# A new order of neighbourhood attention and mixers, unread products in TensorE's waits, loads given out slot by slot, and ends cut into halves and quarters

**Profiler page.** The page is one execution under the profiler, slowest core; times in us unless marked ns, Lnnn a source line. Parts: engine busy times, 40 slices in busy tenths (PEclk is TensorE's granted clock), DMA queues, the critical chain, the costliest instruction groups (busy, mean ns, idle before and its releaser), DMA issues.

```text
span 1425.7 us, 15744 instructions
## 1 busy us (share of the span) xinstructions
PE 1033.5 (72%) x6768; PEld 557.3 (39%) x6768; DVE 473.7 (33%) x884; ACT 285.6 (20%) x492; POOL 55.9 (4%) x78
## 2 busy tenths in 40 slices
PE   7999998899977887665655656556666565655656
PEld 6977885699966852111111111111111111111113
DVE  5877777777877230110101101011011010110103
ACT  6436565544344310000000000000000000000001
POOL 0006200000000000000000000000000000000000
PEclk9999999899999989777888878887688888878878
DMA  9654169244530799999999999999999999999995
GB/s 383 249 224 175 66 260 369 94 152 165 190 119 1 291 404 428 429 428 429 429 428 429 428 429 430 428 430 429 428 429 429 428 429 428 430 428 429 429 430 237
DMA packets 36622, 487.29 MB, mean 342 GB/s; under 512 B 4200, under 2 KB 5897, under 8 KB 6729
## 3 DMA queue, kind: packets, MB, share of 16 engines
q1 hardware_dynamic: 35720, 484.71, 81.3%
q10 hardware_dynamic: 832, 1.57, 0.3%
HBM read 485.22 MB, written 1.05 MB: 341 GB/s over the span
## 4 chain that ended last, share of the span: by engine, by line
DMA 51%; PE 33%; DVE 9%; ACT 3%; issue 2%; POOL 1%; DVEq 0%; SPq 0%; ACTq 0%
DMA ring<-in_expert_w 37%; PE ps L272 32%; DMA few<-in_expert_w 7%; DMA late<-in_expert_w 6%; DVE xT L1678 2%; ACT ring_r L320 1%; DMA ring<-in_pieces 1%; DVE ring_r L326 1%; DVE ring L576 1%; POOL hT L760 0%; DVE U L1650 0%; DVE V L1650 0%; POOL hT L762 0%; PE ps L1688 0%; ACT hT L1365 0%
## 5 line engine op out<-in xcount | busy, mean ns | idle before, releaser
L272 PE MATMUL ps<-late_r,ring_r 128*128 128x256 f32 x832 | 155.3, 287 | 12.5 <-DVE hT_r L485 10.6
L272 PE MATMUL ps<-ring,G 128*32 128x512 f32 x608 | 106.5, 838 | 76.0 <-DMA ring<-in_expert_w 76.0
L272 PE MATMUL ps<-ring,hT 128*32 128x512 f32 x608 | 103.6, 817 | 76.8 <-DMA ring<-in_expert_w 76.8
L272 PEld LDWEIGHTS ps<-late_r,ring_r 128*128 128x128 f32 x832 | 131.2, 192 | 16.4 <-DVE ring_r L340 10.6
L272 PE MATMUL ps<-hT_r,ring_r 128*128 128x256 f32 x400 | 113.1, 283 | 0.0
L326 DVE TENSOR_TENSOR ring_r<-ring,ring_r 128x2048 fp32r<-128x2048 f32 (+1 forms) x44 | 98.7, 2277 | 32.8 <-ACT ring_r L320 32.7
L272 PE MATMUL ps<-U_r,ring_r 128*128 128x256 f32 x480 | 107.8, 284 | 0.4 <-DVE hT_r L493 0.3
L272 PE MATMUL ps<-late,U 128*128 128x256 f32 (+2 forms) x402 | 84.4, 473 | 17.7 <-DVE xT L1678 9.3
L272 PE MATMUL ps<-late,G 128*32 128x512 f32 (+1 forms) x352 | 62.9, 782 | 36.7 <-DMA late<-in_expert_w 36.7
L320 ACT ACTIVATE ring_r<-ring 128x2048 fp32r<-128x2048 f32 (+1 forms) x44 | 81.6, 1894 | 7.3 <-DMA ring<-in_pieces 4.6
L272 PEld LDWEIGHTS ps<-ring,G 128*32 128x32 f32 x608 | 19.7, 133 | 162.2 <-DMA ring<-in_expert_w 125.3
(11 more groups left out here) (326 smaller groups left out, 1258.8 us busy)
## 6 DMA issues: line engine op xcount, KB each, us to landing
ring<-in_expert_w SPq DMA_DIRECT2D x116, 2048.0 KB, 45.7
late<-in_expert_w SPq DMA_DIRECT2D x57, 2048.0 KB, 45.4
ring<-in_pieces SPq DMA_DIRECT2D x20, 2048.0 KB, 8.7
few<-in_expert_w SPq DMA_DIRECT2D x19, 2048.0 KB, 46.0
ring<-in_wmodt SPq DMA_DIRECT2D x8, 2048.0 KB, 8.2
ring<-in_wmodk SPq DMA_DIRECT2D x4, 2048.0 KB, 8.9
ring<-in_pieces SPq DMA_DIRECT2D x2, 1024.0 KB, 8.6
ring<-in_pieces SPq DMA_DIRECT2D x1, 1792.0 KB, 12.0
```

Source lines behind the costliest of these rows:

```text
L272: mm = lambda e, o, l, r, st, sp_=True, sk=False: e.matmul(o, l, r, start=st, stop=sp_, skip_group_check=sk)
```

**Old kernel.**

- median of 3 runs: 1427.36 us (1426.22 to 1428.79)
- profiled execution, its own time: 1427.64 us
- span in the trace: 1425.7 us
- granted TensorE clock, mean: 0.875
- TensorE busy: 1033.5 us (72%)
- VectorE busy: 473.7 us (33%)
- ScalarE busy: 285.6 us (20%)
- GpSimd busy: 55.9 us (4%)
- DMA read: 485.22 MB, 341 GB/s over the span
- chain that ended last: DMA 51%, TensorE 33%, VectorE 9%, ScalarE 3%

**Task.**

```python
def stick_breaking_layer(x, norm_g, w_in, w_out): ...    # layer 0: 16 heads of 64
def mla_layer(x, ...): ...                              # layer 1: latent attention, 8 heads, causal softmax
def neighbourhood_attention(q, k, v, k_ctx, v_ctx, rpb): ...
...
def expert_choice_ffn(h, w_router, w1, w3, w2):
    B, L, _ = h.shape
    cap = EC_CAPACITY * L // N_EXPERTS              # 32 tokens for each of 16 experts
    aff = jax.nn.softmax((h @ w_router).astype(jnp.float32), axis=-1)
    gate, idx = lax.top_k(jnp.swapaxes(aff, 1, 2), cap)
    b_idx = jnp.arange(B)[:, None, None]
    xe = h[b_idx, idx]
    a = jnp.einsum('becd,edf->becf', xe, w1)
    u = jnp.einsum('becd,edf->becf', xe, w3)
    y = jnp.einsum('becf,efd->becd', jax.nn.silu(a) * u, w2)
    y = y * gate[..., None].astype(y.dtype)
    return jnp.zeros_like(h).at[b_idx, idx].add(y)
...
# second block, its only layer (256 tokens, width 1024):
        def head_groups(attn, hy_in, cf_in):
            hy = hyena_mixer(hy_in, ...)            # two long convolutions, 256 channels
            cf = conformer_conv(cf_in, ...)         # 31 taps, layer norm, silu, 256 channels
            return jnp.concatenate([attn, hy, cf], axis=-1) @ w_out[l]
        h = modulate(rmsnorm(x, norm1_g[l]), sh1, sc1)
        q, k, v, hy_in, cf_in = jnp.split(h @ w_in[l], splits, axis=-1)
        ...
        attn = neighbourhood_attention(heads(q), heads(k), heads(v), heads(kc), heads(vc), na_rpb[l])
        x = x + g1 * head_groups(attn, hy_in, cf_in)
        h2 = modulate(rmsnorm(x, norm2_g[l]), sh2, sc2)
        x = x + g2 * expert_choice_ffn(h2, router_w[l], expert_w1[l], expert_w3[l], expert_w2[l])
    return rmsnorm(x, final_norm_g)
```

**Modification.**

- Neighbourhood attention: ScalarE's copies of transposes come ahead of its weight splits; four conv_lo (chunks 41 to 44) go from VectorE to GpSimd; layer norm, Hyena product and gate stand at other steps; the last transposes and the router's bias (router_b) come ahead of the first half projections, and these take their chunks in another order.
- pe_idle puts products that nobody reads on TensorE (a count for each place): ahead of the first projection, in latent attention, in neighbourhood attention, and between the steps of the choice of tokens.
- The four late slots are given out singly, each when its own tile has been read for the last time, where one wait for all of them stood before.
- The first weights and the first tokens are loaded and split in quarters instead of halves.
- The last piece of the last expert is loaded and multiplied in two halves, and its scatter and sums of squares are laid between the last products.

```diff
@@ -325,19 +325,31 @@
         e.tensor_tensor(r_(w), w, r_(h), ALU.subtract).then_inc(s["w_lo"], 1)
-    w0h = lambda u, i: view((u, 0))[:, 4 * i:4 * i + 4, :]
+    w0h = lambda u, i: view((u, 0))[:, 2 * i:2 * i + 2, :]
     def conv_hi0(e, i):
-        if i:
+        if i == 3:
             wait_landed(e, ("W", 0))
         else:
-            e.wait_ge(s["ld_w0"], 16)
+            e.wait_ge(s[f"ld_w{i}"], 16)
         e.activation(r_(w0h("H", i)), w0h("W", i), ACT.Copy).then_inc(s["w0_hi"], 1)
...
         e.wait_ge(s["w0_hi"], i + 1)
         e.tensor_tensor(r_(w0h("W", i)), w0h("W", i), r_(w0h("H", i)), ALU.subtract).then_inc(s["w0_lo"], 1)
+    def pe_idle(e, n, b=5):
+        for _ in range(n):
+            mm(e, bank[b][:, 256:384], c_("ident"), c_("nones"), True, True, True)
+    def pe_idle0(e, n):
+        e.wait_ge(s["pad"], 1)
+        for _ in range(n):
+            mm(e, bank[3][:, :], identb, b16[:, :], True, True, True)
...
@@ -1015,14 +1027,19 @@
     def pe_k_tr(e):
+        e.wait_ge(s["gate_r"], 6)
+        pe_idle(e, 3, 3)
         for t in range(2):
             e.wait_ge(s["kt_d"], t + 1)
...
                 k = e.transpose(bank[TURN[(22 + t) % 3]][:, n * 128:(n + 1) * 128], krb[t][:, n * 128:(n + 1) * 128], c_("ident"))
             k.then_inc(s["tr_p"], 1)
+        pe_idle(e, 6, 3)
         e.wait_ge(s["kt_d"], 4)
         for hp in range(4):
+            if hp == 1:
+                pe_idle(e, 5, 3)
             wait_turn(e, 24 + hp)
             for n in range(4):
...
@@ -1390,9 +1409,10 @@
     def pe_na_o(e, i):
         hp, t = i // 2, i % 2
-        e.wait_ge(s["na_tc"], 2 * i + 2)
         if t == 0 and hp:
             e.wait_ge(s["na_u"], hp)
+        pe_idle(e, (0, 0, 0, 0, 2, 3, 0, 0)[i])
+        e.wait_ge(s["na_tc"], 2 * i + 2)
         for j in range(4):
             for u in (2 * i, 2 * i + 1):
...
@@ -1575,25 +1595,29 @@
     rowv = lambda w_: w_.rearrange("(p c) n -> p c n", p=128)
-    first_free = [USE[("W", 21)] % NSLOT, USE[("H", 21)] % NSLOT, 6, 7, 8, 9] + [USE[(k, p)] % NSLOT for p in (22, 23) for k in "WH"]
+    first_free = [USE[("W", 21)] % NSLOT, USE[("H", 21)] % NSLOT, 7, 8, 6, 9] + [USE[(k, p)] % NSLOT for p in (22, 23) for k in "WH"]
     moe_slot = lambda q: first_free[q % NMOE]
     moe_landed = lambda q: (SLOT_LOADS[moe_slot(q)] if moe_slot(q) < NSLOT else 0) + 16 * (q // NMOE + 1)
     def moe_view(q):
-        c = 2 if q % 12 < 8 else 4 if q < 180 else 16
-        return slots[moe_slot(q)][:, 0:SLOT].rearrange("p (c n) -> p c n", c=c)
+        c = 2 if q % 12 < 8 and q < 180 + 8 else 4 if q < 180 else 16
+        return slots[moe_slot(q)][:, 0:SLOT if q < 191 else SLOT // 2].rearrange("p (c n) -> p c n", c=c)
     def sp_expert(e, q):
-        ex, j = q // 12, q % 12
+        ex, j = min(q // 12, 15), min(q % 12, 11) if q < 192 else 12
         if q >= NMOE:
             e.wait_ge(s["me_pc"], q - NMOE + 1)
...
             e.wait_ge(s["proj"], LAST[21])
         elif q == 2:
-            e.wait_ge(s["na_o"], 8)
-            e.wait_ge(s["na_u"], 4)
+            e.wait_ge(s["hy_m"], 10)
+            e.wait_ge(s["na_s"], 4)
+        elif q == 3:
             e.wait_ge(s["hy_g"], 8)
             e.wait_ge(s["cf_m"], 12)
+        elif q == 4:
+            e.wait_ge(s["na_s"], 8)
+        elif q == 5:
             e.wait_ge(s["rt_p"], 1)
         elif q == 6:
...
@@ -1602,7 +1626,10 @@
             src = (W1, W3)[j // 4][ex, j % 4]
         else:
-            src = W2[ex, j - 8].rearrange("p (c n) -> p c n", c=4 if ex < 15 else 16)
+            src = W2[ex, min(j, 11) - 8]
+            if q >= 191:
+                src = src.rearrange("p n -> (p n)").rearrange("(i p n) -> i p n", i=2, p=128)[q - 191]
+            src = src.rearrange("p (c n) -> p c n", c=4 if ex < 15 else 16)
         e.dma_start(moe_view(q), src).then_inc(slot_sem[moe_slot(q)], 16)
...
@@ -1661,13 +1688,17 @@
             e.wait_ge(s["me_y0"], ex + 1)
             e.wait_ge(s["me_y1"], ex + 1)
-        if ex == 15:
+        if ex == 15 and i < 3:
             e.wait_ge(s[("me_y0", "me_y1")[i % 2]], 16 + i // 2)
         if i >= 2 and ex < 15:
...
             if ex == 15 and c >= 4:
                 e.wait_ge(s["me_sc"], 120 + c - 3)
+            if ex == 15 and c >= 6:
+                if c == 7:
+                    pe_expert_out(e, 15, 4)
+                e.wait_ge(s[("me_y1", "me_y0")[c % 2]], 17 + c % 2)
             k = mm(e, sc_bank(ex, c), ysb[:, c * 128:(c + 1) * 128], sg[ex % 2], True)
             if ex == 15 or c % 2:
...
@@ -1722,9 +1753,10 @@
         else:
             if j >= 2:
-                e.wait_ge(s[("me_y0", "me_y1")[j % 2]], 16)
+                e.wait_ge(s[("me_y0", "me_y1")[j % 2]], 14 + j // 2 + 1)
+            n = W.shape[2]
             for r in range(16):
-                k = mm(e, bank[4 + j % 2][32 * (r % 4):32 * (r % 4) + 32, 0:T], ht[ex % 2][:, r * 32:(r + 1) * 32],
+                k = mm(e, bank[4 + j % 2][32 * (r % 4):32 * (r % 4) + 32, 0:n], ht[ex % 2][:, r * 32:(r + 1) * 32],
                        W[:, r, :], r < 4, r >= 12, True)
         k.then_inc(s["me_pc"], 1)
...
@@ -1734,7 +1766,8 @@
         else:
             e.wait_ge(s["me_pc"], 12 * ex + 9 + j)
-            o, y = ysb[:, j * T:(j + 1) * T], bank[4 + j % 2][:, 0:T]
+            a, n = (j * T, T) if j < 3 else (3 * T + 128 * (j - 3), 128)
+            o, y = ysb[:, a:a + n], bank[4 + j % 2][:, 0:n]
         if ex:
             e.wait_ge(s["me_sp"], 4 * ex)
...
@@ -1796,9 +1829,9 @@
         loads = [u for u in STREAM if u[0] != "H"]
         e.dma_start(PC[:, :], I["cols"]).then_inc(s["ld_pc"], 16)
-        src0 = I["pieces"][0:2048 * 128].rearrange("(i p c n) -> i p c n", i=2, p=128, c=4)
-        e.dma_start(w0h("W", 0), src0[0]).then_inc(s["ld_w0"], 16)
-        e.dma_start(w0h("W", 1), src0[1]).then_inc(slot_sem[0], 16)
+        src0 = I["pieces"][0:2048 * 128].rearrange("(i p c n) -> i p c n", i=4, p=128, c=2)
+        for i in range(4):
+            e.dma_start(w0h("W", i), src0[i]).then_inc(s[f"ld_w{i}"] if i < 3 else slot_sem[0], 16)
         e.dma_start(CC[:, 0:128], I["consts"][:, 0:128]).then_inc(s["ld_ones"], 16)
         issue(loads[1])
...
@@ -1903,10 +1937,16 @@
             if i < 8:
                 pe_ml_s(e, i)
+            if i == 8:
+                e.wait_ge(s["mod_0"], 2)
+                pe_idle(e, 3)
             if 0 <= i - 2 < 8:
                 pe_ml_t(e, i - 2)
+            if i >= 9:
+                pe_idle(e, (4, 5)[i - 9])
             if 0 <= i - 3 < 8:
                 pe_ml_o(e, i - 3)
+        pe_idle(e, 4)
         pe_proj(e, 26, ready=("sp_lo", lambda c: 8 + c + 1), **XM)
         for g in range(27, 30):
...
@@ -1925,33 +1965,41 @@
             pe_proj(e, g, **X2)
         for i in range(11):
+            if i == 0:
+                pe_idle(e, 3)
             if i in (1, 5):
                 pe_hy_t(e, i // 4)
             if i == 2:
+                pe_idle(e, 0)
                 pe_hy_f(e, 0)
             if i == 4:
...
             if i == 6:
                 pe_hy_f(e, 1)
-            if i == 8:
-                pe_hy_i(e, 1)
+            if i in (1, 3):
+                pe_idle(e, {1: 5, 3: 3}[i])
             if i < 8:
                 pe_na_s(e, i)
...
                 pe_na_o(e, i - 3)
             if i == 9:
+                pe_na_t(e, 7)
+                pe_router_b(e)
                 e.wait_ge(s["na_e"], 14)
-                pe_proj(e, 45, ready=("sp_lo", lambda c: 16 + c - 3), cs=(4, 5, 6, 7), last=False, **XN)
+                pe_proj(e, 45, ready=("sp_lo", lambda c: (19, 20, 17, 18)[c - 4]), cs=(6, 7, 4, 5), last=False, **XN)
             if i == 10:
                 e.wait_ge(s["na_e"], 15)
-                pe_proj(e, 46, ready=("sp_lo", lambda c: 16 + c - 3), cs=(4, 5, 6, 7), last=False, **XN)
+                pe_proj(e, 46, cs=(4, 5, 6, 7), last=False, **XN)
             if i == 1:
                 pe_cf_mean(e)
             if i == 3:
                 pe_cf_var(e)
-            if 0 <= i - 2 < 8:
+            if 0 <= i - 2 < 7:
                 pe_na_t(e, i - 2)
-        pe_router_b(e)
+            if i == 8:
+                e.wait_ge(s["hy_m"], 8)
+                pe_idle(e, 0, 6)
+                pe_hy_i(e, 1)
         for g in (45, 46):
             pe_proj(e, g, ready=("sp_lo", lambda c: 16 + c + 5), cs=(0, 1, 2, 3), first=False, **XN)
...
@@ -1966,8 +2014,10 @@
         pe_rms_all(e, 4)
         pe_tokens(e, (0, 1))
+        pe_idle(e, 6)
         pe_aff_tr(e)
         pe_tokens(e, (2, 3))
+        pe_idle(e, 20)
         pe_slot_tr(e)
         pe_gather(e, 0)
...
@@ -1985,12 +2035,13 @@
         pe_expert_out(e, 15, 1)
         pe_scatter(e, 15, 0)
+        pe_scatter(e, 15, 1)
+        pe_out_sum(e, 0)
         pe_expert_out(e, 15, 2)
-        pe_scatter(e, 15, 1)
+        pe_out_sum(e, 1)
         pe_scatter(e, 15, 2)
-        for i in range(3):
-            pe_out_sum(e, i)
         pe_expert_out(e, 15, 3)
+        pe_out_sum(e, 2)
```

(96 more changed lines are left out.)

**Predicted.** From the first expert's product on, the kernel is a 428 GB/s DMA stream, so its end moves with that product. Savings of 7 + 1 + 3 + 2 + 0.5 + 3 = 16.5 us give 1411 us, range 1402 to 1420 us.

**Effect.**

| | before | after |
|---|---|---|
| median | 1427.36 us | 1418.89 us (1416.74 to 1419.65) |
| span in the trace | 1425.7 us | 1417.8 us |
| granted clock, mean | 0.875 | 0.885 |
| VectorE busy | 473.7 us | 481.6 us |
| GpSimd busy | 55.9 us | 74.5 us |

A forecast was written before the change was run, and what follows sets the result against it.

The forecast's parts named there:

- 6 us had been forecast for the clock: Granted clock to be regained: 1 us in neighbourhood attention, 3 us in choice of tokens, 2 us in latent attention.
- 0.5 on the slots: Expert stream: four pieces start as soon as their own tile is free, closing a gap of about 0.5 us.
- The end moves with the first expert's product: Expert stream: 182 pieces behind the first product, at 512.43 us, take 892 us, provided ten pieces have landed by then.
- 7 us from the new order of neighbourhood attention and 1 us of clock there: Neighbourhood attention: weight splits leaving the chain save 7 us of about 11 us; unread products regain 1 us of clock.
- strongest counter-case: Slower GpSimd splits delay second filter product and output projection, unread products overrun their waits: 1432 us; chance of slower 0.04.
- 2 us in latent attention: Latent attention: 2 us counted, with the clock granted at 0.93 over 33 us.
- 3 us in the choice of tokens: Choice of tokens, 495 to 513 us, clock granted at 0.62: unread products bring back 3 us.
- The quartered first weights bring nearly nothing: Kernel start: quartered first weights gain nearly nothing, as the weights behind them come late all the same.
- 3 us behind the last landing: Kernel end, 18.1 us from 1407.63 us: work laid ahead of that landing and halved last product, copy, scatter save 3 us.

**Why the prediction had the direction right and the size wrong.**

**The main cause of the 8.5 us is TensorE's clock, brought back by the unread products.** Put alone into the kernel before, in latent attention and the choice of tokens only, they gave 1420.3 us (ratio 0.9948, interval 0.9933 to 0.9963), as much as the whole change (0.9953, 0.9938 to 0.9969): 6.9 us under the kernel before in the same runs, where 6 us had been forecast for the clock. By the traces 3.7 and 3.3 us of it came in these two stages, and 2.8 us in neighbourhood attention, which had no such product. In the changed kernel the clock rose from 0.62 to 1.00 in 495 to 513 us and from 0.89, 0.96 and 0.93 to 1.00 in three stretches of latent attention. Without them the changed kernel took 1429.3 us (1.0016), longer than the kernel before. All the rest of the change, gains and losses together, comes to nothing, where 10.5 of the forecast 16.5 us had been put on it (7 on the new order, 3 on the end, 0.5 on the slots).

**"The end moves with the first expert's product": right.** It moved from 512.43 to 504.23 us, 8.2 us, and the end by 7.9 us. In the eight kernels of this study, with first products between 494.3 and 516.7 us, what follows took 912.2 to 914.2 us. In the changed kernel all ten pieces had landed by then (7 GB/s from 500 to 505 us), and the stream from the first product up to the last expert's last input piece was 0.5 us shorter (880.5 to 880.0 us), as forecast; no run has the slots' change alone.

**"7 us from the new order of neighbourhood attention and 1 us of clock there": wrong, and the largest miss.** From the first scores to the choice of tokens the changed kernel saved 2.2 us. The step that failed said that splits moved to GpSimd leave VectorE's chain and cost nothing there. In the kernel before, four of ScalarE's splits and two of VectorE's stood in the chain that ended last, 11.8 us; in the changed kernel one of ScalarE's is left there, so the splits did leave it. But each GpSimd split of 4.5 us held one short VectorE instruction until it ended: four of 0.41 to 0.49 us took 4.4 to 4.8 us, 16.9 us of holding for 9.2 us of splits removed. Three of the four lay in the chain that ended last. TensorE's longest wait in the stage was now one of 4.1 us, for VectorE, and from 450 to 464 us the clock was granted at 0.76 as before, so the forecast 1 us of clock didn't come. With the splits back on VectorE, all else kept, the kernel took 1412.3 us (0.9899) and the stage was 7.2 us shorter; with them on GpSimd in the kernel before, 1428.9 us (1.0022, interval 1.0012 to 1.0032), slightly slower than without the move. With each GpSimd split cut in eight the kernel took 1408.8 us (0.9871) and the stage was 10.5 us shorter: 18.4 us under the kernel before in the same runs. That is near the forecast 16.5 us in sum only: the stage gave 12.7 us against before, where 8 us had been forecast. With short instructions the order and the engine were sound, and the length of GpSimd's single instruction undid them. The forecast had named GpSimd's slowness as its strongest counter-case, but for the wrong reason: it thought of what waits for the split, not of what runs beside it.

The Trainium skill, SBUF — State Buffer, section "Who interferes with whom", says that only the port pair shared by VectorE and GpSimd causes contention, "and it's an exclusive lock". The traces agree: 4.75 instead of 0.42 us beside a whole split, 0.96 us beside one cut in eight, and a reciprocal with one input untouched at 1.75 us. One input alone is no safeguard in the traces: a TENSOR_SCALAR with one tensor input took 4.74 instead of 0.41 us. The Trainium skill, GPSIMD Engine Reference, section 3.1, gives 2293 ns on VectorE and 4497 ns on GpSimd for a float32 addition of two tensors with 2048 elements in each partition; the rows have 2.29 and 4.52 us for the subtraction.

**"2 us in latent attention": too small.** The stretch from layer 0's attention to neighbourhood attention shrank by 4.2 us (286.9 to 282.7), and by 3.7 us with the unread products alone. The term was mis-sized because it was read from 282 to 315 us only (0.93): from 240 to 256 and from 256 to 282 us, also latent attention, the clock had been 0.89 and 0.96. By these three rows 5 us of clock were lost (an estimate: each length times what its clock lacks), and all three are at 1.00 in the changed kernel.

**"3 us in the choice of tokens": right.** 17.9 us became 14.4 us. The wait of 4.1 us is filled by 40 records of unread products in 4.63 us, and the 32 real ones behind them take 3.84 us instead of 6.75 us. Before and after:

```profile
504.77 0.39 PE L1527 MATMUL ps<-late,U 16*128 16x16 f32 x2 [4.11 <-DVE U L1522]
505.75 6.75 PE L272 MATMUL ps<-S,V 128*128 128x128 f32 x32 [0.58 <-DVE S L1535]
```

```profile
494.48 4.63 PE L272 MATMUL ps<-late 128*128 128x128 f32 x40
499.59 0.29 PE L1547 MATMUL ps<-late,U 16*128 16x16 f32 x2 [0.48 <-DVE U L1542]
500.46 3.84 PE L272 MATMUL ps<-S,V 128*128 128x128 f32 x32 [0.58 <-DVE S L1555]
```

**"The quartered first weights bring nearly nothing": the stretch with them became 1.6 us longer.** TensorE had its early products some 2.3 us sooner, and at 57.5 us stood where it had stood before: a product that started at 57.45 us behind a wait of 0.73 us for VectorE now starts at 57.52 us behind one of 2.02 us. From 45 to 105 us the clock was granted at 0.97 instead of 1.00, which over 60 us is 1.8 us, an estimate. Layer 0's attention began at 110.9 to 111.7 us in all five kernels with quarters and at 109.3 to 109.8 us in the three with halves; one of the five had no unread product at the start, so it isn't those. Quarters alone weren't run, so that they are the cause is not shown.

**"3 us behind the last landing": wrong, it was none.** The forecast took the 18.1 us behind TensorE's last wait for a piece, the third of four output pieces, as time that starts with a landing ahead of which TensorE is free. That wait was 0.44 us: TensorE came hardly sooner than the piece, so what is laid ahead of the third product isn't laid into waiting time. Nor was the fourth piece waited for: the kernel before had it by 1412 us (16 GB/s from 1411 us, none behind) and multiplied it at 1414.01 us. The changed kernel has TensorE wait 1.43 us for VectorE's copy ahead of the third product, and starts that product late, with its piece present: 16.1 us behind the product with the last input piece, 14.7 us in the kernel before. From the product with the last input piece to the end it took 33.5 us instead of 32.7 us, and 32.9 us with only the old order of products put back. That the halved last product then brings nothing is read from the last two of these numbers.

Sum of the stages, before to after: + 1.6 - 4.2 - 2.2 - 3.4 + 0.3 = -7.9 us, the difference of the spans.

**What to carry to other kernels.**

Before work goes to GpSimd to relieve VectorE, look at what VectorE does at the same time: an instruction with two tensors in SBUF (on-chip memory), or a TENSOR_SCALAR from SBUF to SBUF, stood in these traces until GpSimd's present instruction ended. Cut GpSimd's work into short instructions, and look in the profile before for a short VectorE instruction that is three times its usual length beside a GpSimd one. A wait for a load is slack only for as long as its row says, and work laid ahead of it must fit into that.

**What the runs showed that wasn't expected.**

- Cutting GpSimd's splits in eight made each 1.4 to 1.9 us longer (4.52 to between 5.91 and 6.41 us) and the kernel 10 us faster than with whole ones, and 3.5 us faster by the medians than with the splits on VectorE (ratios 0.9871 and 0.9899, whose intervals just meet).
- With unread products in two other stages and nothing else changed, neighbourhood attention with its mixers became 2.8 us shorter (98.4 to 95.6 us) and its clock from 430 to 464 us rose from 0.90 to 1.00, with the same waits of TensorE. That is one trace of each kernel; whether it comes back in every run, and why, is not shown.
- With the four splits on GpSimd in the kernel before, each of them held one VectorE instruction too, two of them only for its last microsecond: 8.7 us of holding for 9.2 us of work removed. A split cost the more, the earlier in it VectorE reached an instruction that is held.
